# Prompt delta rule in 64-wide blocks, two chunks stacked on the partition halves, and five strands of prompt work merged into one order

## The edit

The two chunks of a tile lie on the two halves of the partitions, and every matrix of a head is 128 x 64: the upper half is chunk 0's 64 x 64 block, the lower half chunk 1's. A product over the heads (`each_block`) has 16 matmuls of 64 x 64 in place of 8 of 128 x 128 and fills one PSUM bank in place of two. VectorE's and ScalarE's instructions on these matrices have 512 columns in place of 1024 (or one instruction in place of two). The recurrent state lies on 128 partitions, odd heads on the lower half, so its instructions have 256 columns in place of 512. The two tiles have separate working buffers and three PSUM banks each. The barrier between delta rule and prompt attention is gone. On TensorE, ScalarE and VectorE the two tiles, the recurrence, the norms and the attention units are generators, and `merge` puts their steps into one fixed order by a number that each step yields. SyncE loads `w_out` ahead of the merged part, and all four parts of the query weights behind it.

```diff
...
+def tile_time(t, stage):
+
+    return 10 * stage + t
+
+
+def chunk_time(c, stage):
+
+    return 10 * (17 + 3 * c + stage)
+
+
+def norm_time(t, stage):
+
+    return 10 * (23 + 6 * t + stage) + 2
+
+
+def unit_time(u, stage):
+
+    return 10 * (4 * u + stage) + 5
+
+
+def merge(*streams):
+
+    due = [next(s, None) for s in streams]
+    while any(d is not None for d in due):
+        k = min((d, k) for k, d in enumerate(due) if d is not None)[1]
+        due[k] = next(streams[k], None)
+
+
...
-        NAMES = ("attnT", "TT", "qeT", "nwT", "vb", "kd", "GG", "EX", "EXI", "LT", "T0", "P1", "kT", "kq", "kb", "kbe",
-                 "qe")
-        work = (dl.take(1024), dl.take(1024), dl.take(1024), dl.take(1024), db.take(1024), db.take(1024),
-                db.take(1024), db.take(2048), db.take(512), db.take(512), db.take(512))
-        per = [dict(zip(NAMES, tuple(dl.take(n) for n in (1024,) * 4 + (512,) * 2) + work)) for _ in range(2)]
-        decayed = per[0]["EXI"][:, 0:512]
-        vnw = [dl.take(512), dl.take(512)]
-        st = dl.take(512)
-        otok = [dl.take(512), dl.take(512)]
-        eglT = db.take(32)
+        dl, db, de = Area(arena, A_AT, W_AT), Area(side, 0, SIDEW), Area(arena, C_AT + MIXW, M_AT)
+        hTflat = hT[:, :, :].rearrange("p c n -> p (c n)")
+        KEPT, WORK = ("attnT", "TT", "qeT", "nwT", "vb", "kd"), ("GG", "EX", "EXI", "LT", "kT", "qe", "kb", "kbe")
+        per = [dict(zip(KEPT, [dl.take(512) for _ in KEPT])) for _ in range(2)]
+        for t, area in ((0, dl), (1, db)):
+            per[t].update(zip(WORK, [area.take(512) for _ in WORK]))
+            per[t].update(kq=db.take(1024), T0=per[t]["qe"], P1=per[t]["kT"])
+        decayed, st = db.take(256), db.take(256)
...
-        plan_tile(0)
-        plan_tile(1)
+        for t in range(2):
+            bk.among, bk.at = (3 * t, 3 * t + 1, 3 * t + 2), 0
+            plan_tile(t)
+        bk.among, bk.at = tuple(range(6)), 0
         for c in range(4):
-            bk.plan("vn", c)
-            bk.plan("oo", c)
+            bk.plan("vn", c, 2)
+            bk.plan("oo", c, 2)
             bk.plan("st", c)
         for t in range(2):
             bk.plan("oT", t)
-        bk.plan("S", (0, 0))
-        bk.plan("S", (0, 1))
+        bk.among, bk.at = (6, 7), 0
         for u in range(8):
-            if u < 7:
-                bk.plan("S", (u + 1, 0))
-                bk.plan("S", (u + 1, 1))
+            bk.plan("S", (u, 0))
+            bk.plan("S", (u, 1))
             bk.plan("PT", u)
             bk.plan("O", u)
+        bk.among, bk.at = tuple(range(8)), 0
         for t in range(2):
             bk.plan("y", 2 * t)
...
+            def each_block(l, name, i, parts):
+
+                bk.wait_free(pe, l, name, i)
+                for h in range(NH):
+                    cols = slice(h * HD, (h + 1) * HD)
+                    for c in range(2):
+                        rows = slice(64 * c, 64 * c + 64)
+                        last = mm(bk.ap(name, i)[rows, cols], *parts(rows, cols))
+                last.then_inc(bk.full_sem(name, i), 1)
...
+                for n, s in enumerate(LEV[t]):
+                    before = LEV[t][n - 1] if n else None
+                    yield tile_time(t, 4 + 2 * n if n else 5)
+                    lm_ready[t].wait(pe, l, n + 1)
+                    if n:
+                        bk.wait_out(pe, l, *(("dd", (t, before)) if n > 1 else ("p1", (t, 1))))
+                        each_block(l, "p1", (t, s), lambda rows, cols: (q["GG"][rows, cols], q["T0"][rows, cols]))
+                        yield tile_time(t, 5 + 2 * n)
+                        bk.wait_out(pe, l, "p1", (t, s))
+                        if n > 1:
+                            bk.wait_out(pe, l, "dt", (t, before))
+                        if s != LEV[t][-1]:
+                            each_block(l, "dd", (t, s), lambda rows, cols: (q["TT"][rows, cols], q["P1"][rows, cols]))
+                        each_block(l, "dt", (t, s), lambda rows, cols: (q["P1"][rows, cols], q["TT"][rows, cols]))
+                    else:
+                        each_block(l, "p1", (t, s), lambda rows, cols: (q["GG"][rows, cols], ident[rows, rows]))
...
+                yield tile_time(t, 16)
+                bk.wait_out(pe, l, "dt", (t, LEV[t][-1]))
+                for c in range(2):
+                    bk.wait_free(pe, l, "wT", t, c)
+                for h in range(NH):
+                    for c in range(2):
+                        rows, cols = slice(64 * c, 64 * c + 64), slice(h * HD, (h + 1) * HD)
+                        last = mm(bk.ap("wT", t, c)[64 * (h % 2):64 * (h % 2) + 64, (h // 2) * HD:(h // 2 + 1) * HD],
+                                  q["kbe"][rows, cols], q["TT"][rows, cols])
+                        if h == NH - 1:
+                            last.then_inc(bk.full_sem("wT", t, c), 1)
+                each_block(l, "u", t, lambda rows, cols: (q["TT"][rows, cols], q["vb"][rows, cols]))
...
+                    yield chunk_time(c, 0)
+                    if c == 0:
+                        state_zeroed.wait(pe, l, 1)
+                    else:
+                        bk.wait_out(pe, l, "st", c - 1)
+                    for k in range(2):
+                        bk.wait_out(pe, l, "wT", t, k)
+                    bk.wait_out(pe, l, "tr", (t, 3))
+                    for p in range(2):
+                        bk.wait_free(pe, l, "vn", c, p)
+                    for k in range(4):
+                        for p in range(2):
+                            half = slice(64 * p, 64 * p + 64)
+                            last = mm(bk.ap("vn", c, p)[rows, k * HD:(k + 1) * HD],
+                                      q["nwT"][half, 256 * hf + k * HD:256 * hf + (k + 1) * HD],
+                                      st[half, k * HD:(k + 1) * HD])
...
-                for t in range(2):
-                    for _ in delta_tile(l, t):
-                        pass
-                for c in range(4):
-                    delta_chunk(l, c)
-                for t in range(2):
-                    onorm_ready.wait(pe, l, t + 1)
-                    transposes(l, "oT", t, 0, [otok[t][:, k * P:(k + 1) * P] for k in range(4)])
+                merge(prompt_tile(l, 0), prompt_tile(l, 1), delta_chunks(l), output_norms(l), prompt_attention(l))
...
-            def attention(l):
-                lfb_ready.wait(pe, l, 1)
-                prompt_scores(l, 0)
+            def prompt_attention(l):
+
                 for u in range(8):
-                    if u < 7:
-                        prompt_scores(l, u + 1)
+                    yield unit_time(u, 0)
+                    if u == 0:
+                        lfb_ready.wait(pe, l, 1)
+                    prompt_scores(l, u)
+                    yield unit_time(u, 2)
                     prompt_values(l, u)
+                    yield unit_time(u, 3)
+                    prompt_outputs(l, u)
...
                 project(l)
                 phase(pe, l, 0)
                 mixc_loaded.wait(pe, l, 1)
-                delta(l)
+                mixers(l)
                 phase(pe, l, 1)
-                attention(l)
-                phase(pe, l, 2)
                 out_projection(l)
                 retrieval(l)
                 expert_sums(l)
-                phase(pe, l, 3)
+                phase(pe, l, 2)
 
 
         @block.scalar
@@ -1459,52 +1548,67 @@
...
+                def level_blocks(n):
+
+                    lm_ready[t].by(tt(heads(q["GG"]), heads(q["LT"]), own(f"lev{LEV[t][n]}"), ALU.mult))
+
+                bk.wait_full(dve, l, "dec", t)
+                level_blocks(0)
+                yield tile_time(t, 5)
+                lm_ready[t].wait(dve, l, 1)
+                tt(heads(TT), own("id_own"), heads(q["GG"]), ALU.subtract)
+                bk.wait_full(dve, l, "p1", (t, 1))
+                bk.wait_full(dve, l, "tr", (t, 3))
+                tt(heads(T), own("id_own"), heads(bk.ap("p1", (t, 1))), ALU.subtract)\
+                    .then_inc(bk.out_sem("p1", (t, 1)), 1)
+                bk.wait_out(dve, l, "p1", (t, 1))
+                level_blocks(1)
+                for n, s in enumerate(LEV[t]):
+                    if n == 0:
+                        continue
+                    yield tile_time(t, 4 + 2 * n)
+                    if s != LEV[t][-1]:
+                        bk.wait_full(dve, l, "p1", (t, s))
+                        level_blocks(n + 1)
+                    yield tile_time(t, 5 + 2 * n)
+                    if s != LEV[t][-1]:
+                        if n > 1:
+                            bk.wait_out(dve, l, "dd", (t, LEV[t][n - 1]))
+                        bk.wait_full(dve, l, "dd", (t, s))
+                        tt(T, T, bk.ap("dd", (t, s)), ALU.subtract).then_inc(bk.out_sem("dd", (t, s)), 1)
+                    if n > 1:
+                        bk.wait_out(dve, l, "dt", (t, LEV[t][n - 1]))
+                    bk.wait_full(dve, l, "dt", (t, s))
```

(134 more changed lines are left out.)

460 lines of the change are left out of this document (218 added, 242 removed).

## The program it belongs to

```python
def delta_chunk(state, q, k, v, g, beta):
    ...
    gc = jnp.cumsum(g, axis=-1)
    decay = jnp.where(incl, jnp.exp(jnp.where(incl, gc[..., :, None] - gc[..., None, :], 0.0)), 0.0)
    kb = k * beta[..., None]
    lower = jnp.where(strict, jnp.einsum('bhid,bhjd->bhij', kb, k) * decay, 0.0)
    rhs = jnp.concatenate([v * beta[..., None], kb * jnp.exp(gc)[..., None]], axis=-1)
    sol = lax.linalg.triangular_solve(lower + jnp.eye(C, dtype=jnp.float32), rhs, ...)
    u, w = sol[..., :HEAD_DIM], sol[..., HEAD_DIM:]
    v_new = u - jnp.einsum('bhik,bhkv->bhiv', w, state)
    attn = jnp.einsum('bhid,bhjd->bhij', q, k) * decay
    o = jnp.einsum('bhik,bhkv->bhiv', q * jnp.exp(gc)[..., None], state) + jnp.einsum('bhij,bhjv->bhiv', attn, v_new)
    new_state = state * jnp.exp(g_last)[..., None] + jnp.einsum('bhik,bhiv->bhkv', k * jnp.exp(g_last - gc)[..., None], v_new)
```

## The kernel as it stood

| what | time |
| --- | --- |
| median of three runs | 2886.66 us (2884.48 to 2889.5) |
| the profiled execution | 2873.09 us, its span 2871.2 us |
| TensorE busy in it | 2370.9 us (83%) |
| VectorE busy | 1431.8 us (50%) |
| ScalarE busy | 583.9 us (20%) |
| GpSimd busy | 1368.4 us (48%) |
| prompt mixers of layer 0, first delta matmul to first matmul of the output projection | 169.4 to 381.2 us |
| prompt mixers of layer 1, the same | 1599.5 to 1811.4 us |

### Its profile

How to read it: one execution, slowest core, us unless ns; L and a number is a source line. 1 busy time by engine, 2 the same in 40 slices (tenths; PEclk the granted TensorE clock), 3 DMA queues, 4 the chain that set the end, 5 groups by cost and what they waited for, 6 DMA issues and landing times.

```text
span 2871.2 us, 27729 instructions
## 1 busy us (share of the span) xinstructions
PE 2370.9 (83%) x9296; PEld 1305.6 (45%) x9296; DVE 1431.8 (50%) x3341; ACT 583.9 (20%) x1450; POOL 1368.4 (48%) x1202
## 2 busy tenths in 40 slices
PE   8978677897989988876699786878989899898664
PEld 5768446443434435521167674554344343263211
DVE  2155336775555645364411553366756456445544
ACT  1132212221212211121111322121212122112110
POOL 0000004877657775467600000057767577646774
PEclk9989689999999998799989895889999999989998
DMA  4300415989999999799932004169899999998996
GB/s 159 105 3 1 143 59 195 360 296 385 395 372 374 391 392 370 259 379 368 339 114 85 3 1 143 59 224 358 295 388 396 387 377 393 390 364 304 359 354 264
DMA packets 305173, 760.83 MB, mean 265 GB/s; under 512 B 43956, under 2 KB 130212, under 8 KB 304778
## 3 DMA queue, kind: packets, MB, share of 16 engines
q0 software_dynamic: 167984, 608.46, 56.4%
q1 hardware_dynamic: 137050, 150.61, 15.8%
HBM read 751.94 MB, written 6.24 MB: 264 GB/s over the span
## 4 chain that ended last, share of the span: by engine, by line
PE 48%; DMA 13%; POOL 12%; issue 11%; DVE 7%; SPq 4%; ACT 2%; another core or an unknown queue 1%; POOLq 1%; DVEq 0%; ACTq 0%
PE psum L879 45%; POOL arena L808 6%; POOL arena L796 5%; DMA arena<-in_peer_v,arena 3%; PE psum L887 3%; DMA arena<-in_peer_u,arena 2%; DVE arena L1674 2%; DMA arena<-in_cache_fox_kv 2%; DMA arena<-in_w_out 2%; SPq L671 2%; SPq L667 1%; DMA arena<-in_cache_dil_kv 1%; DVE arena L2231 1%; DVE side L1674 1%
## 5 line engine op out<-in xcount | busy, mean ns | idle before, releaser
L879 PE MATMUL psum<-arena 128*128 128x512 f32 (+9 forms) x4336 | 1469.8, 485 | 270.8 <-DMA arena<-in_peer_v,arena 105.1
L879 PEld LDWEIGHTS psum<-arena 128*128 128x128 f32 (+7 forms) x4336 | 588.8, 167 | 1062.1 <-issue 874.1
L2231 DVE CUSTOM_DVE_ANT_0 arena<-arena,side 128x1024 f32<-128x1024 f32 x576 | 701.3, 1220 | 541.8 <-DMA arena<-in_peer_u,arena 508.3
L796 POOL DMA_INDIRECT arena<-in_peer_u,arena x576 | 700.9, 1217 | 409.2 <-DVE arena L1674 225.9
L808 POOL DMA_INDIRECT arena<-in_peer_v,arena x576 | 641.7, 1114 | 444.3 <-PE psum L879 294.6
L879 PE MATMUL psum<-hT,arena 128*128 128x288 f32 (+2 forms) x1664 | 346.8, 371 | 4.9 <-DMA arena<-in_peer_wq 2.9
L879 PEld LDWEIGHTS psum<-hT,arena 128*128 128x128 f32 x1664 | 297.3, 206 | 68.7 <-issue 16.1
L1388 ACT ACTIVATE arena<-psum 128x512 f32<-128x512 f32 (+7 forms) x236 | 118.9, 512 | 814.3 <-PE psum L879 384.6
L1640 ACT ACTIVATE arena<-keep,arena 128x128 f32<-128x128 f32 (+1 forms) x560 | 185.2, 383 | 397.1 <-PE psum L879 155.8
L879 PE MATMUL psum<-arena,hT 128*128 128x512 f32 (+8 forms) x640 | 210.2, 457 | 0.9 <-DVE hT L1674 0.9
L879 PE MATMUL psum<-side,arena 128*128 128x128 f32 (+3 forms) x848 | 125.0, 309 | 28.3 <-ACT arena L1388 9.6
(11 more groups left out here) (171 smaller groups left out, 1208.9 us busy)
## 6 DMA issues: line engine op xcount, KB each, us to landing
arena<-in_cache_fox_kv SPq DMA_DIRECT2D x256, 128.0 KB
arena<-in_w_in SPq DMA_DIRECT2D x10, 2048.0 KB, 8.4
arena<-in_peer_wq SPq DMA_DIRECT2D x8, 2048.0 KB, 13.5
arena<-in_cache_dil_kv SPq DMA_DIRECT2D x32, 512.0 KB
arena<-in_peer_wq SPq DMA_DIRECT2D x16, 1024.0 KB
arena<-in_peer_u,arena POOLq DMA_INDIRECT x576
arena<-in_peer_v,arena POOLq DMA_INDIRECT x576
arena<-in_w_out SPq DMA_DIRECT2D x4, 2048.0 KB, 11.5
```

Source lines behind the costliest of these rows:

```text
L796: pool.indirect_dma_start(ubuf[i % NU], None, a["peer_u"].rearrange("l e d -> (l e) d"), expert_rows(l, n, k)).then_inc(u_loaded[i % NU], 16)
L879: return pe.matmul(out, lhsT, rhs, start=start, stop=stop)
L2231: v.tensor_tensor_reduce(ubuf[i % NU], ubuf[i % NU], hrow[:, t, :], 1.0, 0.0, ALU.mult, ALU.add, dots[:, i:i + 1]).then_inc(dot_done, 1)
```

## Timing with the edit

Faster: a run takes 6.4% less time than it did.

The changed kernel takes 2693.09 us (median of ten runs, 2683.77 to 2717.55) where the kernel before took 2882.79 us in the runs beside it. The ratio is 0.9356, with a 95% interval of 0.9326 to 0.9387; on the 2886.66 us that the forecast started from, that is 2701 us. The profiled execution has a span of 2681.9 us against 2871.2, so 189.3 us less.

A forecast was written before the change was run, and what follows sets the result against it. TensorE bounds the two tiles, latency the rest, 212 us a layer. Without matmul overlap 153 us a layer gives 2769 us; with overlap about 120 us gives 2703 us; weighed to 2750 us, range 2695 to 2798 us.

The forecast's parts named there:

- the price of a product: Levels of the tiles: 96 64x64 instructions at 65 ns take 6.2 us a level against 5.8 us, saving TensorE little.
- the case without overlap: Prompt mixers, matmuls one after another: 143 us TensorE plus 10 us stalls, 153 us a layer, kernel 2769 us; weighed somewhat more.
- The case with overlap: Prompt mixers, matmul pairs on different halves overlap: tiles towards 60 us, latency sets about 120 us, kernel 2703 us; weighed less.
- a clock near 0.9: Attention in the merged mixers: some 30 us of TensorE at this clock, in place of 40.6 us.
- The gain of merging: Prompt mixers: the gain is the merging; before, attention ran at a clock of 0.53 with 27 us idle.
- Half-length work on VectorE and ScalarE: Levels of the tiles: mostly off the path, since dt of one level is followed at once by p1 of the next.
- The slower end: Doubled matmuls cost about 120 ns each, not 65: tiles 170 us, mixers some 225, kernel about 2913 us; slower 0.03.
- The barriers and loads: Retrieval query weights start later but have the 29 us of the output projection to land.

## Looking back

### Why the prediction was right, and where a step of it was wrong

The forecast was 2750 us with a range of 2695 to 2798. The ratio puts the changed kernel at 2701 us, 6 us inside the lower end; the median of its own runs, 2693.09 us, is 2 us below it. The direction and the place of the gain were right: 181.6 of 189.3 us of span come from the prompt mixers, 211.8 to 120.5 us in layer 0. The size was too small by some 50 us, and that the time is still inside is owed to the width of the range.

**The main cause.** Two things of nearly equal worth, each shown by taking it away. Merging the five strands gives 64.1 us of layer 0's mixers (184.6 us with the strands in a row, 120.5 as changed). Alternating the successive 64x64 matmuls between the halves of the partitions gives 62.7 us (183.2 us with all blocks of one half first). Of the 62.7 us, some 23 are the direct price at the full clock (an estimate, 0.71 us for each of 32 products); the others came with a granted clock that stayed at 0.50. Against the 211.8 us of before, the two sum to more than 91.3 us, because the form of 64 columns without either costs: with neither, the mixers take 245.6 us and the kernel 2939.66 us, 1.027 of the kernel before. Ten of these 34 us are the attention's, 77.2 us in place of 67.2; the changed kernel no longer issues a unit's scores ahead of the unit before it, which shows once nothing else fills the waits (read from the code, not run by itself). Of the other 24, TensorE's busy time is 18, at a clock of 0.52 to 0.53 in place of 0.83 to 0.88. The rest of the change (shorter instructions on VectorE and ScalarE, separate buffers and banks, one barrier less) is in that slower kernel too, so by itself it does not bring the gain.

**The step that failed: the price of a product.** The prediction took 65 ns for a 64x64 instruction, from the recurrence of before, and got 6.2 us of TensorE for a level against 5.8 us before. It gave the case without overlap somewhat more weight, since no row of before showed any overlap. The runs showed 29 ns an instruction when successive ones lie on different halves: 0.93 us a product, about 2.8 us a level. The 65 ns came from groups in which successive matmuls stay on the same halves (64 of the 224 instructions even read all 128 partitions), so they could not tell what alternating ones do. The 5.8 us were a little high as well: the two rows that they were added up from overlap, and start to start the first 32 instructions of a level took 3.65 us and not 3.81. The Trainium skill, TensorEngine Tiling (Array Packing), section Key Properties, says that different tiles of the array can execute weight loads and matmuls in parallel. The trace agrees: 0.93 us a product when they alternate, 1.64 us when they do not, at the same clock. The table Theoretical Speedup of the same page of the Trainium skill has up to 2x for a dimension of at most 64; here it was 1.8. Whether two matmuls run at once, or one's weight load behind the other's matmul, these rows do not tell.

**The case with overlap was the right one.** It had the mixers at about 120 us and the kernel at 2703 us; 120.5 us were measured. The 120 us were an estimate of latency, though, and TensorE is idle for 27 of the 120.5 us and busy for 93. The forecast of 2750 us was a weighing of this case and of 2769 us without overlap.

**The case without overlap was mis-sized too.** It assumed a clock near 0.9 and 153 us of mixers. Built, with all blocks of one half first, it takes 183.2 us, since the granted clock stayed at 0.50 for 90 us although TensorE was busy all of them. That the clock would follow from merging alone was wrong: merging closes the gaps, and with one half at a time the clock was low with no gaps at all.

**The gain of merging was right in kind.** The prediction named filled gaps and the low clock of the attention stretch, 0.53 with 27 us idle. With the attention placed behind the rest it takes 77.3 us at 0.50, and spread among the other strands it adds only 42 us, from 78.3 to 120.5 us of mixers. The other 29.0 us of merging come from tile 1, recurrence and norms running beside tile 0.

**Half-length work on VectorE and ScalarE.** The prediction called it mostly off the path. In the merged levels this holds: TensorE has no wait at all from 213 to 230 us (17.00 us busy of 17.00). Nor does it show in the recurrence: with the strands in a row, recurrence and norms go from 28.0 to 20.5 us, but TensorE's busy time falls from 18.8 to 11.7 us there, and the waits for VectorE in front of the norms' transposes stay at 7.8 us against 7.7. What fell is the recurrence's own matmuls, 224 instructions in 9.9 us in place of 14.58, since most of them alternate halves too. No run has the narrow matmuls with full-length work on the other engines.

**The slower end.** The way in which the kernel could have ended slower was one short matmul costing 120 ns in place of 65. With the strands in a row and one half first it is nearly that: 96 instructions take 8.67 us at the low clock, 90 ns each, and so built the kernel is slower than before. It takes both to get there: with one half first alone the kernel is at 0.9853 of the kernel before, with the strands in a row alone at 0.9865.

**The barriers and loads.** TensorE shows no wait for the query weights that now start later, between 290 and 400 us or in layer 1 between 1618 and 1700 us. The output projection follows in one run (30.56 us at a clock of 0.91, against 29.38 at 0.94 before). The time outside the mixers is 7.7 us shorter in the profiled execution (189.3 less 181.6). That remainder was not examined; single executions of the changed kernel differ by more than this (2683.77 to 2717.55 us).

### What to carry to other kernels

When small matmuls are cut out of a large block-diagonal one, put successive ones on different halves of the partitions, and check the spacing in the timeline: the same 32 instructions took 0.93 us in one loop order and 1.64 us in the other at the full clock, and 1.97 and 3.31 us at the low one. Where only the inputs or only the outputs can alternate, try that: in the recurrence either was enough. A rate read from a stretch where successive matmuls stay on the same halves says nothing about alternating ones. Independent chains that each wait for another engine are worth merging into one static order, here 64.1 of 184.6 us; a stretch with a low granted clock and short gaps is the first to spread among others.

### What the runs showed of the hardware

The granted clock does not follow TensorE's busy time alone. With 64x64 matmuls of one half at a time the engine was busy for 90.00 of 90.00 us at a granted clock of 0.50 (1.2 GHz). With the same matmuls alternating between the halves it was busy for 17.00 of 17.00 us at 1.00 (2.4 GHz), and both kernels came from a dip to 0.6 at the same place. The Trainium skill, TensorE: Matmul & The Clock Gate, Part 1, says that the gate goes by how busy the engine has been recently. Read as busy time in the trace, that does not hold here, and the measurement decides; which property of the array's work counts was not isolated.

The return of the clock can be graded. With 12 of 32 products on one half at a time it was back at 1.00 by the same time as with none; with 20 it came back within the stretch from 213 to 230 us (0.69 in the mean); with all 32 it came back only after 305 us. Layer 1 of the same executions repeats it: 1.00 from 1541 to 1585 us with 12 products, 0.51 from 1551.0 to 1571.8 us and then 1.00 with 20, and 0.50 from 1594.5 to 1690.0 us, busy for all 95.50 us, with 32.

One kind of alternation is enough. In the variant with the strands in a row, at a clock of 1.00, a group of 16 recurrence matmul instructions took 0.68 us when only its outputs alternated between the halves, 0.68 us when only its inputs did, and 1.09 us when neither did: 31 ns from start to start against 58 ns.

At the low clock the alternation pays as well. A product of one half at a time takes 3.31 us there and 1.97 us when alternating, as two rows of TensorE's timeline show, the first of the variant with the strands in a row and one half first, the second of the one with the strands in a row and the halves alternating (mean granted clock around them 0.52 and 0.50):

```profile
190.26 3.31 PE L905 MATMUL psum<-arena 64*64 64x64 f32 x32 [1.51 <-DVE arena L1779]
```

```profile
191.81 1.97 PE L905 MATMUL psum<-arena 64*64 64x64 f32 x32 [1.52 <-DVE arena L1779]
```

Both rows are the second product of tile 0, after a wait for VectorE of nearly the same length.
